# LayerNorm operands and reloads issued in the last unit's steps, x1 transposed two chunks behind, setup of layer 2 and the sample's affine step spread

## The edit

- The loads of gain and bias and of R2 and R3 are issued at step 3 of the last unit of projections (n = NU - 1), ahead of R0 and R1, which stay at step 0 of n = NU. For that the last unit's projections take the order with q and k first.
- The transposes of x1, and the copy of them out of PSUM, run two chunks behind instead of one. In the steps of n = NU, LayerNorm stands ahead of the state update on VectorE, and the bf16 copy of x1 ahead of the state's on ScalarE.
- In the loop over tc, the store of x1 and the load of gated tiles are issued ahead of layer 2's constants.
- The setup of layer 2 (`wsTb`, `bsb`, `cbT`) starts two chunks earlier, and `cbT` is made over four chunks.
- In the second half of layer 2, the sample's gain and bias on GpSimd are spread between the units, and its scale and shift by `wb8` move from VectorE (three operations on 16x2048) to ScalarE (eight on 16x256).

```diff
         sxb_act = sem("sxb_act")
+        smx_act = sem("smx_act")
 
...
         smx_dve = sem("smx_dve")
+        wb_dve = sem("wb_dve")
         o_dve = sem("o_dve")
...
 
-            return (0, 1, 2, 3, 4, 5, 6, 7) if n == 0 else (0, 1, 4, 5, 2, 3, 6, 7)
+            return (0, 1, 2, 3, 4, 5, 6, 7) if n in (0, NU - 1) else (0, 1, 4, 5, 2, 3, 6, 7)
 
...
                         sample_gated(n // 4 - 1)
-                    if n == NU and c > 0:
-                        flush(c - 1)
+                    if n == NU and c > 1:
+                        flush(c - 2)
                     if n < NU:
...
                     transposes(Z, xsb, 8, NS, strn_full)
-                if tc == 12:
+                if tc == 10:
                     pe.wait_ge(ones_pool, 1)
...
                     out_proj(tc, nh, RING + (PO,))
-                flush(tc - 1)
+                flush(tc - 2)
                 if tc == 4:
...
                         tc = 8 * hf + j
-                        if hf == 0 and s == 0 and j == 2:
-                            flush(15)
+                        if hf == 0 and s == 0 and j in (1, 3):
+                            flush(14 + j // 2)
                         pt = take(('v', hf, s, j), next_bank('v', (0, 1, 2, 3)))
...
                         gate(g)
+                        if n == NU and c > 0:
+                            x1_bf16(c - 1)
                         state(g)
...
                         values(n, ib)
-                    if n == NU and c > 0:
-                        x1_bf16(c - 1)
-                        x1_T(c - 1)
+                    if n == NU and c > 1:
+                        x1_T(c - 2)
             normal(NG - 1)
...
                     act.activation(xsb[:], Rs[:], AF.Copy).then_inc(sxb_act, 1)
-                x1_T(tc - 1)
+                x1_T(tc - 2)
             x1_bf16(15)
...
                     for j in range(8):
-                        if hf == 0 and s == 0 and j == 2:
-                            x1_T(15)
+                        if hf == 0 and s == 0 and j in (1, 3):
+                            x1_T(14 + j // 2)
                         i = 32 * hf + 8 * s + j
...
                     np_ = 128 if u[2] < 4 else NS
+                    if u == (1, 0, 3, 1):
+                        act.wait_ge(mv_st, 16)
+                        act.wait_ge(wb_dve, 1)
+                        for gi in range(8):
+                            gp = gvs[:, gi * 256:(gi + 1) * 256]
+                            act.activation(gp, gp, AF.Identity, scale=wb8[:, gi:gi + 1], bias=wb8[:, 8 + gi:9 + gi]).then_inc(smx_act, 1)
                     act.wait_ge(u_full, q + 1)
...
                         masked(g)
+                        if n == NU and c > 0:
+                            normal(c - 1)
                         state(g)
-                    if n == NU and c > 0:
-                        normal(c - 1)
                     if g > 1:
...
                     dve.tensor_copy(XTs[:], v3(bankb[Z][:, 0:8 * NS], 8)).then_inc(strn_dve, 1)
+                if tc == 9:
+                    dve.tensor_scalar(wb8[:], wb8[:], 0.5, None, ALU.mult).then_inc(wb_dve, 1)
                     dve.wait_ge(set_ld, 48)
...
                     m = step(dve.tensor_scalar(blcol[:], blcol[:], 0.5, None, ALU.mult))
-                if tc == 13:
+                if tc == 11:
                     dve.wait_ge(dve_seq, m)
                     dve.wait_ge(sp_st, 16 * H)
-                    for i in range(2):
-                        dve.wait_ge(set_full, i + 1)
-                        for gi in range(4 * i, 4 * i + 4):
-                            for ft in (2 * gi, 2 * gi + 1):
-                                dve.scalar_tensor_tensor(cbT[:, ft, :], bank[(X, Y)[i]][:, gi % 4 * 128:(gi % 4 + 1) * 128], blcol[:, ft:ft + 1],
-                                                         bsb[:, gi, :], ALU.mult, ALU.add).then_inc(set_dve, 1)
+                if 11 <= tc < 15:
+                    i = (tc - 11) // 2
+                    dve.wait_ge(set_full, i + 1)
+                    for gi in (2 * (tc - 11), 2 * (tc - 11) + 1):
+                        for ft in (2 * gi, 2 * gi + 1):
+                            dve.scalar_tensor_tensor(cbT[:, ft, :], bank[(X, Y)[i]][:, gi % 4 * 128:(gi % 4 + 1) * 128], blcol[:, ft:ft + 1],
+                                                     bsb[:, gi, :], ALU.mult, ALU.add).then_inc(set_dve, 1)
                 for nh in range(2):
...
                     else:
-                        if u[1] == 0:
-                            dve.wait_ge(mv_st, 16)
-                            g3 = gvs[:].rearrange("p (a b) -> p a b", a=8)
-                            a = step(dve.tensor_tensor(g3, g3, wb8[:, 0:8].unsqueeze(2).to_broadcast([NS, 8, 256]), ALU.mult))
-                            dve.wait_ge(dve_seq, a)
-                            a = step(dve.tensor_tensor(g3, g3, wb8[:, 8:16].unsqueeze(2).to_broadcast([NS, 8, 256]), ALU.add))
-                            dve.wait_ge(dve_seq, a)
-                            a = step(dve.tensor_scalar(gvs[:], gvs[:], 0.5, None, ALU.mult))
-                            dve.wait_ge(dve_seq, a)
+                        dve.wait_ge(smx_act, 8)
                         dve.wait_ge(yt_pool, q - 1)
...
                     rstd(smvt, NS, srstd_pool, False)
-                    for i in range(2):
-                        gp = gvs[:, i * 1024:(i + 1) * 1024]
-                        if i == 0:
-                            pool.wait_ge(smx_dve, 1)
-                        pool.wait_ge(lg_ld[i], 32)
-                        pool.tensor_tensor(gp, gp, lgb[:], ALU.mult).then_inc(gvs_pool, 1)
+
+                def sample_affine(i, add):
+
+                    gp = gvs[:, i * 1024:(i + 1) * 1024]
+                    if add:
                         pool.wait_ge(gvs_pool, 2 * i + 1)
                         pool.tensor_tensor(gp, gp, lbb[:], ALU.add).then_inc(gvs_pool, 1)
+                    else:
+                        pool.wait_ge(smx_dve, 1)
+                        pool.wait_ge(lg_ld[i], 32)
+                        pool.tensor_tensor(gp, gp, lgb[:], ALU.mult).then_inc(gvs_pool, 1)
+
                 for u in ugs:
...
                     q = ugq[u]
+                    if hf == 1 and q - 32 in (1, 2, 4, 5):
+                        sample_affine((q - 32) // 4, (q - 32) % 4 == (2 if q < 36 else 1))
                     pool.wait_ge(gu_act, q + 1)
...
                     g = 4 * (n - 1) + c
-                    if n == NU and c == 0:
-                        sp.wait_ge(po_full, 4 * (NU - 1))
-                        sp.wait_ge(rope_dve, 4 * NU)
-                        for k in range(4):
-                            load_R(k)
+                    if n == NU - 1 and c == 3:
                         sp.wait_ge(rope_pool, 4 * NU)
                         load_ln(0)
+                        load_R(2)
+                        load_R(3)
+                    if n == NU and c == 0:
+                        sp.wait_ge(po_full, 4 * (NU - 1))
+                        load_R(0)
+                        load_R(1)
                     load_state(g + 3)
...
                 load_R(tc)
+                if tc == 7:
+                    sp.wait_ge(sgt_pool, 4)
+                    sp.dma_start(out=Rs[:], in_=di['xs']).then_inc(xs_ld, 16)
+                store_R(tc - 1)
+                load_gated(tc + 2)
                 if tc == 4:
...
                     sp.dma_start(out=causal[:], in_=di['causal']).then_inc(set_ld, 16)
-                if tc == 7:
-                    sp.wait_ge(sgt_pool, 4)
-                    sp.dma_start(out=Rs[:], in_=di['xs']).then_inc(xs_ld, 16)
-                store_R(tc - 1)
-                load_gated(tc + 2)
             store_R(15)
```

More of the change, by code:

```diff
@@ L1260, in gpsimd_program @@
                     rstd(smvt, NS, srstd_pool, False)
-                    for i in range(2):
-                        gp = gvs[:, i * 1024:(i + 1) * 1024]
-                        if i == 0:
-                            pool.wait_ge(smx_dve, 1)
+                def sample_affine(i, add):
+                    gp = gvs[:, i * 1024:(i + 1) * 1024]
+                    if add:
+                        pool.wait_ge(gvs_pool, 2 * i + 1)
+                        pool.tensor_tensor(gp, gp, lbb[:], ALU.add).then_inc(gvs_pool, 1)
+                    else:
+                        pool.wait_ge(smx_dve, 1)
                         pool.wait_ge(lg_ld[i], 32)
                         pool.tensor_tensor(gp, gp, lgb[:], ALU.mult).then_inc(gvs_pool, 1)
-                        pool.wait_ge(gvs_pool, 2 * i + 1)
-                        pool.tensor_tensor(gp, gp, lbb[:], ALU.add).then_inc(gvs_pool, 1)
                 for u in ugs:
@@ L1362, in sync_program @@
                     g = 4 * (n - 1) + c
+                    if n == NU - 1 and c == 3:
+                        sp.wait_ge(rope_pool, 4 * NU)
+                        load_ln(0)
+                        load_R(2)
```

(8 more changed lines are left out.)

## What the kernel has to compute

```python
def _retention_block(q, k, v, s0, lg):
    ...
    scores = jnp.einsum('bihd,bjhd->bhij', q, k) * decay[None]
    o = jnp.einsum('bhij,bjhe->bihe', scores, v)
    o = o + jnp.einsum('bihd,bhde->bihe', q, s0) * cross[None, :, :, None]
    s1 = jnp.exp(L * lg)[None, :, None, None] * s0 + jnp.einsum('bjhd,bjhe->bhde', k_dec, v)

def _retention_mixer(x, s0, pos, w_in, gn_gain, w_out):
    q, k, v, g = jnp.split(x @ w_in, ...)   # q and k rotated
    s1, o = lax.scan(step, s0, chunks)      # then normalised per head
    y = (jax.nn.silu(g) * o) @ w_out

def _chunk_mlp_mixer(x, w_in, ln_g, ln_b, w_s, b_s, w_out):
    u, v, g = jnp.split(x @ w_in, 3, axis=-1)
    u = jax.nn.gelu(u, approximate=False)
    v = _layer_norm(jax.nn.gelu(v, approximate=False), ln_g, ln_b)
    mixed = jnp.einsum('gij,bcjgd->bcigd', ws, vc) + b_s   # ws causal, per chunk of 128
    y = u * mixed * jax.nn.silu(g)
    return y @ w_out, v
```

## Baseline

| what | value |
|---|---|
| time, median of 3 runs | 1314.73 us (1314.51 to 1315.41) |
| the profiled execution, its time | 1315.3 us |
| its span on the slowest core | 1313.8 us |
| spans of the 8 cores | 1281.7 to 1313.8 us |
| TensorE busy | 1196.2 us, 91% |
| VectorE busy | 776.6 us, 59% |
| ScalarE busy | 442.3 us, 34% |
| GpSimd busy | 508.1 us, 39% |
| chain that ended last | TensorE 73%, issue 7%, DMA 6%, VectorE 6%, GpSimd 4%, ScalarE 3% |
| granted TensorE clock, slowest core | 0.953 |

### Its profile

The page is one execution under the profiler, slowest core; times in us unless marked ns, Lnnn a source line. Parts: engine busy times, 40 slices in busy tenths (PEclk is TensorE's granted clock), DMA queues, the critical chain, the costliest instruction groups (busy, mean ns, idle before and its releaser), DMA issues.

```text
span 1313.8 us, 20753 instructions; the slowest of 8 cores (1281.7 to 1313.8 us)
## 1 busy us (share of the span) xinstructions
PE 1196.2 (91%) x5866; PEld 516.5 (39%) x5866; DVE 776.6 (59%) x1188; ACT 442.3 (34%) x635; POOL 508.1 (39%) x699
## 2 busy tenths in 40 slices
PE   2899998999999989999486998999999999899997
PEld 1333333443333333433132443444444434344443
DVE  1355655666466656665444786665557747555577
ACT  0344443555445544553221223333320132233200
POOL 3345444555365546554121212143342205443321
PEclk9888888999999999999787999999999999999999
DMA  9995564647564585569437555943347493133432
GB/s 160 195 226 167 145 191 114 187 159 186 164 183 159 166 210 145 175 193 230 122 105 184 181 193 128 182 108 65 65 70 171 124 153 69 36 65 65 72 121 99
DMA packets 72109, 188.24 MB, mean 143 GB/s; under 512 B 7088, under 2 KB 15568, under 8 KB 65584
## 3 DMA queue, kind: packets, MB, share of 16 engines
q0 software_dynamic: 8496, 54.66, 25.4%
q1 hardware_dynamic: 46096, 98.69, 24.7%
q10 hardware_dynamic: 17408, 33.56, 6.8%
HBM read 180.53 MB, written 61.01 MB: 184 GB/s over the span
## 4 chain that ended last, share of the span: by engine, by line
PE 73%; issue 7%; DMA 6%; DVE 6%; POOL 4%; ACT 3%; SPq 1%; POOLq 0%; DVEq 0%; ACTq 0%
PE ps L636 15%; PE ps L518 15%; PE ps L407 9%; PE ps L605 6%; PE ps L405 6%; PE ps L417 6%; DMA sb_slab<-w 2%; PE ps L494 2%; PE ps L463 2%; DMA sb_lnb<-ln_bias 2%; PE ps L452 2%; PE ps L484 2%; PE ps L388 1%; PE ps L447 1%; DMA y<-sb_R 1%
## 5 line engine op out<-in xcount | busy, mean ns | idle before, releaser
L636 PE MATMUL ps<-sb_XT,sb_slab 128*128 128x512 bf16 x1024 | 232.6, 381 | 7.6 <-ACT sb_gelu L802 4.8
L405 PE MATMUL ps<-sb_XT,sb_slab 128*128 128x512 bf16 x512 | 128.8, 398 | 24.4 <-DMA sb_identb<-ident 24.4
L636 PEld LDWEIGHTS ps<-sb_XT,sb_slab 128*128 128x128 bf16 x1024 | 98.0, 98 | 117.0 <-issue 11.3
L1281 POOL TENSOR_TENSOR sb_YT<-sb_gelu,sb_mixt 128x512 bf16<-128x512 f32 x64 | 81.2, 1269 | 141.0 <-DVE sb_mixt L1090 136.5
L518 PE MATMUL ps<-sb_slab,sb_gTi 128*128 128x512 bf16 x512 | 122.0, 398 | 9.4 <-DMA sb_gTi<-gscr 9.4
L417 PE MATMUL ps<-sb_slab,sb_XT 128*128 128x512 bf16 x512 | 127.0, 393 | 0.0
L407 PE MATMUL ps<-sb_slab,sb_XT 128*128 128x512 bf16 x512 | 126.8, 393 | 0.0
L1184 POOL TENSOR_TENSOR sb_gt<-sb_on,sb_sg 128x512 bf16<-128x512 f32 x64 | 81.1, 1268 | 111.7 <-ACT sb_on L704 110.5
L605 PE MATMUL ps<-sb_slab,sb_XT 128*128 128x512 bf16 x512 | 111.7, 379 | 2.1 <-ACT sb_gvs L791 2.1
L518 PE MATMUL ps<-sb_slab,sb_YT 128*128 128x512 bf16 x512 | 111.5, 379 | 2.1 <-POOL sb_YT L1281 2.0
L698 ACT ACTIVATE sb_s1b<-sb_stu 128x1024 bf16<-128x1024 f32 x64 | 67.6, 1057 | 129.0 <-DVE sb_stu L869 102.0
(11 more groups left out here) (147 smaller groups left out, 1892.8 us busy)
## 6 DMA issues: line engine op xcount, KB each, us to landing
sb_slab<-w POOLq DMA_DIRECT2D x47, 1024.0 KB, 14.3
sb_stu<-st SPq DMA_DIRECT2D x64, 512.0 KB, 4.0
ss<-sb_stu ACTq DMA_DIRECT2D x64, 512.0 KB, 4.8
gscr<-sb_gTo SPq DMA_DIRECT2D x64, 128.0 KB, 3.7
sb_gTi<-gscr SPq DMA_DIRECT2D x16, 512.0 KB, 5.0
sb_R<-x SPq DMA_DIRECT2D x16, 512.0 KB, 5.5
x1scr<-sb_R SPq DMA_DIRECT2D x16, 512.0 KB, 3.0
sb_R<-x1scr SPq DMA_DIRECT2D x16, 512.0 KB, 4.4
```

Source lines behind the costliest of these rows:

```text
L405: ins = pe.matmul(pt, col[s % 6][:, i, k, :], XT[:, b, k, :], start=(k == 0), stop=(k == 7))
L636: ins = pe.matmul(pt, col[sl % 6][:, t, k, :], XT[:, 2 * hf + bl, k, :], start=(k == 0), stop=(k == 7))
L1281: pool.tensor_tensor(YT[:, 4 * u[1] + u[2], 512 * u[3]:512 * u[3] + 512], gelu[q % 3][:], mixt[q % 2][:], ALU.mult).then_inc(yt_pool, 1)
```

## Timing with the edit

The kernel now needs 1.4% less time.

| | before | changed |
|---|---|---|
| time, median | 1315.07 us | 1296.62 us |
| ratio, 95% interval | | 0.986 (0.983 to 0.989) |
| span of the profiled execution | 1313.8 us | 1293.7 us |
| TensorE busy | 1196.2 us | 1198.2 us |
| granted clock, slowest core | 0.953 | 0.958 |

The change is faster by 18 us, where 37 were forecast. TensorE's busy time is 2 us longer, not shorter, so the 20 us by which the span fell are time in which TensorE had stood idle. The slowest core of both executions ran the stretch from 100 to 250 us at clock 0.85, so that stretch cancels.

A forecast was written before the change was run, and what follows sets the result against it. TensorE, at 91% of the span, was taken to bound the kernel. The terms 22 + 8 + 4 + 3 + 4 = 41 us, less 4, came off 1315.07 us: predicted 1278 us, range 1266 to 1293.

The forecast's parts named there:

- less waiting for the bf16 copy of x1: Steps joining the two layers: of 29.8 us that TensorE's transposes wait for this copy, some 22 go.
- the gated tiles: One output projection waits 9.4 us for tiles queued behind layer 2's constants; asked for earlier, 8 us go.
- slow clock: Steps joining the two layers: less idling of TensorE returns some of the slow clock, about 4 us.
- layer 2's setup: The stretch with this setup has 4.9 us without TensorE work, of which 3 go.
- the sample's affine work: Second half's gate stretch: 6.7 us without TensorE work, held by this work on GpSimd and VectorE; 4 go.
- another core might be the slowest: With DMA already 90% busy in the first step, the reason for taking 4 us off the 41 us sum.
- a wait of 15.7 us: One wait of the transposes for x1's copy, because LayerNorm gain and bias land 24.3 us after issue.
- a new wait of about 4 us: First step: expected because R0 and R1 now queue behind gain, bias, R2 and R3.
- late R0 and delayed state loads: Slower case, 1321 us, chance of slower 0.02: R0 and R1 hold VectorE; SyncE's rotary wait delays sample-state loads.
- The later steps: Steps of 20 us become about 12 at full clock; VectorE's chain still leaves 1 to 1.5 us wait in three.

## Afterwards

### Why the prediction was right in direction and wrong in size

The forecast was 1278 us, with a range of 1266 to 1293, and 1296.6 us were measured: of 37 us forecast, 18 came. The sum behind it was 22 us for less waiting for the bf16 copy of x1, 8 for the gated tiles, 4 for slow clock, 3 for layer 2's setup and 4 for the sample's affine work, less 4 because another core might be the slowest and DMA was 90% busy already. That the changed kernel took 1278.2 us on another chip is a coincidence: the kernel before took 1300.0 us there, so the gain was 22 us.

**What gave the gain.** The main cause is the order of work on ScalarE and VectorE in the last steps, where layer 1 ends and x1 is made. Before, the bf16 copy of x1 stood on ScalarE behind the sample state's work, which stands behind a residual of the same step, so in each of the later steps TensorE ran one half of an output projection, waited 4.6 us for the copy, and ran the other half with the granted clock at 0.50 for the first 4.4 us. With the copy ahead of that work, and LayerNorm ahead of VectorE's state update, a step takes 13.6 us instead of 19.6: from chunk 2's output projection to chunk 4's 24.8 us instead of 37.2. These two moves alone, in the kernel before, gave 13.7 us (ratio 0.9895, 0.9869 to 0.9921). The early loads of gain, bias, R2 and R3, with the projections' order that they need, gave nothing that can be measured: with them put back the changed kernel kept its time (ratio 0.9833 beside 0.9825, each known to about 0.002), and alone they made the kernel before slower (1.0034, 1.0021 to 1.0048).

**The step that failed: the first step, where the early loads were to remove a wait of 15.7 us and to cost "a new wait of about 4 us".** The prediction took the late LayerNorm gain and bias for the main wait, and gave R0, the read of x for chunk 0, which now queued behind them, R2 and R3, about 4 us. VectorE waited 16.0 us for R0, after 2.0 us before (10.3 to 16.0 us on the eight cores, after 0 to 5.9). R0 was not only queued: SyncE issues in order, and ahead of R0 stood a state load that waits for the store of an earlier state. That store took 21.6 us among the loads that had been moved ahead, where the median is 4.8, so R0 was issued at 618.4 us; before, it went out at 600.7 us. For TensorE this made 5.2 us for a weight slab, which it had not waited for before, 2.9 us for the sample state's update that stands behind R0, and clock 0.79. The stretch from chunk 0 to chunk 2 went from 42.2 to 38.0 us only, and from 37.1 to 36.0 on the average of the eight cores. So of the 11.7 us (15.7 less 4) forecast for this place 4.2 came on the slowest core; it is the largest part of what is missing. The gated tiles are short by 4 us, layer 2's setup by 2.6, and 2.6 us were lost ahead of the first output projection, where the cores at the same clock differ by as much (605.4 to 609.0 us in the kernel before). The prediction did name late R0 and delayed state loads, as what would make the kernel slower as a whole (1321 us); it did not take them as a part that cancels the early loads' gain.

The Trainium skill, "DMA: Bandwidth & Descriptors", section "Issuing engines are not separate DMA queues", says that transfers issued by ScalarE, SyncE and GpSimd run on the same 16 engines and interleave. The trace fits that: the store that took 21.6 us was issued by ScalarE, and what was in flight beside it by SyncE and GpSimd. With R0 and R1 issued ahead of that state load VectorE's wait fell from 14.5 to 10.0 us on core 5 and the kernel's time did not, so the issue order is one part of the delay; that the rest is the amount in flight is argued, not shown.

**Two terms of the sum were also too large from the start.** The waits were those of the slowest core, core 1: 29.8 us for the copy, and 9.4 us for the gated tiles. Core 7, which ended 0.7 us sooner, waited 24.1 and 5.8 us, and the longest wait for the copy was 5.2 to 15.7 us over the eight cores. And 4.9 of the 29.8 us were not in the steps: they are waits of 2.3 and 2.6 us for the copies of the last two chunks, at 792 and 806 us. The 4.9 us that the prediction read as TensorE's idle time around layer 2's setup (776 to 808 us) are these same two waits. The 22 us were the 29.8 less some 8 of new waits, so they held the 4.9 already, and 3 us were counted twice:

```profile
792.56 0.61 PE L388 MATMUL ps<-sb_identb,sb_xb 128*128 128x128 bf16 x8 [2.26 <-ACT sb_xb L734]
...
806.58 0.61 PE L388 MATMUL ps<-sb_identb,sb_xb 128*128 128x128 bf16 x8 [2.60 <-ACT sb_xb L734]
```

**The gated tiles, 8 us.** Their wait went, but the next load in SyncE's order, x for chunk 5, landed behind the three constants and held VectorE 11.9 us and TensorE 7.5 us. Chunk 4 to chunk 7 gained 3.8 us on the slowest core; on three other cores of before it had been 32.8 to 33.3 us already, and after it is 32.2 to 33.8 on all eight. With the constants two chunks later that stretch took 26.5 to 28.3 us, which shows them as the cause, and TensorE then waited 3.2 us elsewhere for VectorE's product of two of them. The wait was moved down the same queue, not removed.

**Layer 2's setup, 3 us.** From chunk 7 to layer 2 it gave 0.4 us, and 1.6 were lost just behind. Chunk 14's wait of 2.3 us is gone there, but chunk 7's output projection takes 9.1 us instead of 7.1, in slow clock behind the 7.5 us wait. Chunk 15's transposes stand in layer 2 in both kernels; they waited 2.6 us and now wait 3.4 us. ScalarE's timeline of the changed kernel shows why:

```profile
787.14 1.06 ACT L736 ACTIVATE sb_xb<-sb_R 128x1024 bf16<-128x1024 f32 x1 [3.73 <-DVE sb_R L956]
788.21 1.28 ACT L788 ACT_TABLE_LOAD   x1
789.50 0.60 ACT L788 ACTIVATE sb_gelu<-ps 128x512 f32<-128x512 f32 x1
790.00 1.02 ACT L741 ACTIVATE sb_XT<-ps 128x1024 bf16<-128x1024 bf16 x1
```

Chunk 14's copy out of PSUM, which frees the bank for chunk 15, stands behind the table load and the first GELU.

**Right.** The later steps: 1 to 1.5 us of waiting for VectorE's chain in each was forecast, and 0.5 and 1.0 us are there, with the full clock back. The sample's affine work in the second half: 4 us forecast, 3.4 measured from the last v matmul to the last matmul (207.4 to 204.0). No run isolated it, but the traces divide cleanly: the u and g units behind the last v matmul take 141.2 to 141.6 us, averaged over the cores, in the three kernels without this part of the change, and 135.8 to 137.4 us in the five with it. The term for slow clock, 4 us, cannot be judged by itself: over the same work, chunk 0's output projection to chunk 4's, the granted clock rose from 0.81 to 0.89.

Of the gain of 22 us on the later chips the two moves are 14. The other 8 are the rest of the change together: the sample's affine work, 4 to 5 us by the traces just named, the second chunk of distance, layer 2's setup and SyncE's new order in the later chunks. No run separated them.

### What to carry to other kernels

Before a load is made earlier, read what it will be in flight with, and what stands behind it in its issuer's program: a load that comes sooner can make another transfer later, and an in-order issuer waiting for that one holds everything after it. When a wait is long once and short many times, price the two apart: here the one long wait was replaced by another, while the short ones came from the order of work and cost the clock as well. Price a wait over all cores and not on the slowest alone, since the next core ends almost as late, and check that two terms of a sum are not the same idle time. And when the first load in a queue is freed, look at the next load of the same queue before counting the gain.

### What the hardware showed that was not expected

A 512 KB store by ScalarE took 21.6 us to land (20.9 us in two other runs), where the median is 4.8 us, while some 3 MB of loads were in flight; loads of x of the same size took a median of 11.7 us in that stretch (594 to 630 us). Such stores are not new: in the kernel before one took 19.7 us in the same stretch and the slowest of all took 21.2 us. New is that R0's issue stood behind one of them.

The second LayerNorm operation on VectorE takes 1.28 us, but 2.21 us in each of the last steps, where GpSimd runs its 128x512 multiplication (L1188) at that moment, as the timelines of the two engines in the changed kernel show:

```profile
646.82 2.21 DVE L956 SCALAR_TENSOR_TENSOR sb_R<-sb_R,sb_lmvt,sb_lnb 128x1024 f32<-128x1024 f32 x1 [0.54 <-POOL sb_lmvt L1136]
```

```profile
646.69 1.26 POOL L1188 TENSOR_TENSOR sb_gt<-sb_on,sb_sg 128x512 bf16<-128x512 f32 x1
```

GpSimd's ends at 647.95; from there to VectorE's end at 649.03 are 1.08 us. In the kernel before GpSimd's multiplication of one step ran from 647.31 to 648.57 us and VectorE's operation began at 650.49, and it took 1.28 us. The Trainium skill, "SBUF — State Buffer", section "SBUF: two separate sides", says that a VectorE operation with two SBUF inputs and a GpSimd operation that reads SBUF exclude each other on a shared port pair, which the one that starts first holds to its end. The times fit that but for 0.2 us, the 1.08 us being less than 1.28; no run here took one of the operations away.
